# Second attention: score products behind the turning in every step, idle products there left out

## What was changed

In every step up to 29 the score products of step s+2 now stand behind the turning of step s, where they stood only from step 26 on. That puts them in front of the value products of the same step, since `pv(s)` is the first thing of the next turn of the loop. The idle products of steps 17 to 24, and the function that issues them, are gone.

```diff
-            def busy_heads(n):
-                pe.wait_ge(lo_done, T_AO2 * 2 + 1)
-                at = 2 * (T_AO2 % 4) % 4 * HALF
-                for _ in range(n):
-                    pe.matmul(ps[4][:, 2 * P:4 * P], W_hi[:, at:at + P], W_hi[:, at:at + 2 * P], start=True, stop=True)
...
-                if 16 < s <= 24:
-                    busy_heads(4)
                 if s > 16:
                     pv(s - 1)
                 if s == 16:
                     pe.wait_ge(head_var, 5)
-                if s < 26:
-                    qk(s + 2)
                 turn_probs(s)
                 if s > 27:
                     spread(s)
-                if 26 <= s < 30:
+                if s < 30:
                     qk(s + 2)
```

## What the kernel has to compute

```
def block_fn(args):                      # one block of 128 queries
    ...
    _, sel = lax.top_k(score, topk)      # keys kept for each query
    ...
    logits = jnp.einsum('bqgrd,bqkgd->bqgrk', qg, kg) * scale
    logits = jnp.where(sel_ok[:, :, None, None, :], logits, -1e30)
    p = jax.nn.softmax(logits, axis=-1)
    o = jnp.einsum('bqgrk,bqkgd->bqgrd', p, vg)
```

## Baseline

| | us |
|---|---|
| median of 3 runs | 1719.19 |
| lowest and highest | 1718.7 and 1719.66 |
| the profiled execution | 1717.94 |
| its span, first to last instruction | 1716.2 |
| the 16 steps of the second attention in it | about 660 to 753 |

### One profiled run, no edit

One profiled execution on the slowest core, in us unless ns is written; L12 is line 12 of the kernel. 1 busy time (PEld: TensorE's weight loads), 2 busy tenths in 40 slices (PEclk: granted clock), 3 DMA queues, 4 the chain that ended last, 5 costly groups with the idle time before them and its releaser, 6 DMA issues.

```text
span 1716.2 us, 23299 instructions
## 1 busy us (share of the span) xinstructions
PE 1684.2 (98%) x7891; PEld 1340.9 (78%) x7891; DVE 1015.8 (59%) x2004; ACT 702.6 (41%) x1329; POOL 76.8 (4%) x62
## 2 busy tenths in 40 slices
PE   9999999999999998889999999999999999999999
PEld 7788777778887776567888888887888788888887
DVE  7579776667667698736655553466454633333334
ACT  5365676643343336743333323234223433332322
POOL 0020000000000182100000000000000000000000
PEclk9999999999999999999999999999999999999999
DMA  6232444445531120011555553352233233332333
GB/s 256 62 110 82 168 148 148 150 154 196 193 110 52 60 74 26 1 37 62 201 189 192 190 201 108 129 182 91 88 104 97 80 98 97 95 101 88 97 98 111
DMA packets 56776, 202.84 MB, mean 118 GB/s; under 512 B 6576, under 2 KB 6704, under 8 KB 56560
## 3 DMA queue, kind: packets, MB, share of 16 engines
q1 hardware_dynamic: 56688, 201.68, 35.5%
HBM read 198.38 MB, written 2.10 MB: 117 GB/s over the span
## 4 chain that ended last, share of the span: by engine, by line
PE 89%; DVE 6%; ACT 2%; issue 1%; DMA 1%; SPq 0%; DVEq 0%; ACTq 0%
PE bank L482 26%; PE bank L484 25%; PE bank L483 25%; PE bank L609 2%; PE bank L664 2%; PE bank L643 2%; PE bank L525 1%; PE bank L526 1%; DVE WORK L2003 1%; DVE SM L2002 1%; PE bank L540 1%; DVE W_lo L1476 1%; DVE SB L2086 1%; PE bank L528 1%; PE bank L531 1%
## 5 line engine op out<-in xcount | busy, mean ns | idle before, releaser
L482 PE MATMUL bank<-H_hi,W_hi 128*128 128x512 f32 x1336 | 533.6, 399 | 2.0 <-DVE W_lo L1476 1.0
L483 PE MATMUL bank<-H_lo,W_hi 128*128 128x512 f32 x1336 | 520.6, 390 | 0.0
L484 PE MATMUL bank<-H_hi,W_lo 128*128 128x512 f32 x1336 | 520.5, 390 | 0.0
L1476 DVE TENSOR_TENSOR W_lo<-RAW,W_hi 128x512 fp32r<-128x512 f32 x538 | 353.5, 696 | 173.2 <-ACT W_hi L961 156.8
L961 ACT ACTIVATE W_hi<-RAW 128x512 fp32r<-128x512 f32 x538 | 317.3, 625 | 265.4 <-PE bank L484 236.2
L482 PEld LDWEIGHTS bank<-H_hi,W_hi 128*128 128x128 f32 x1336 | 250.8, 188 | 71.3 <-issue 16.8
L483 PEld LDWEIGHTS bank<-H_lo,W_hi 128*128 128x128 f32 x1336 | 251.0, 188 | 54.7 <-issue 4.8
L484 PEld LDWEIGHTS bank<-H_hi,W_lo 128*128 128x128 f32 x1336 | 250.8, 188 | 53.1
L484 PE MATMUL bank<-A_hi,W_lo 128*128 128x512 f32 x352 | 137.0, 389 | 0.0
L483 PE MATMUL bank<-A_lo,W_hi 128*128 128x512 f32 x352 | 136.9, 389 | 0.0
L482 PE MATMUL bank<-A_hi,W_hi 128*128 128x512 f32 x352 | 136.9, 389 | 0.0
(11 more groups left out here) (272 smaller groups left out, 2069.1 us busy)
## 6 DMA issues: line engine op xcount, KB each, us to landing
RAW<-weights SPq DMA_DIRECT2D x269, 512.0 KB, 3.7
AW<-ada SPq DMA_DIRECT2D x100, 512.0 KB, 3.7
X<-x_t SPq DMA_DIRECT2D x4, 512.0 KB, 6.3
y_t<-X SPq DMA_DIRECT2D x8, 256.0 KB, 2.0
LW<-lru_w SPq DMA_DIRECT2D x1, 1024.0 KB, 12.4
QX<-QR SPq DMA_DIRECT2D x40, 16.0 KB
CROW<-crow SPq DMA_DIRECT2D x1, 512.0 KB, 10.4
ROPE<-rope SPq DMA_DIRECT2D x1, 512.0 KB, 13.2
```

The costliest lines, as they stand in the source:

```text
L482: pe.matmul(dst, wh, ch(hi, k), start=(k == 0), stop=False)
L483: pe.matmul(dst, wh, ch(lo, k), start=False, stop=False)
L484: mm = pe.matmul(dst, wl, ch(hi, k), start=False, stop=(k == chunks - 1))
L1476: dve.tensor_tensor(W_lo[:, w], RAW[:, c:c + HALF], W_hi[:, w], ALU.subtract).then_inc(lo_done, 1)
```

## Expected

No engine fills the middle stretch; the waits between DVE, ACT and PE decide, with DVE gapless from score(23) to score(26). Step shifts rise to +0.76 and end at +0.3 us: 1719.19 + 0.3 = 1719.5 us, range 1716.8 to 1722.5.

## Timing with the edit

The edit hardly moved the run time (+0.16%).

The changed kernel takes 1720.61 us (median of 12 runs, 1717.91 to 1721.59), the kernel before in the same session 1717.97 (12 runs, 1714.56 to 1719.66). The ratio is 1.0016 with an interval of 1.0008 to 1.0023: slower by 2.6 us (3.1 by the means), which is under the 0.2% that counted here as no change. The 1719.19 shown for the kernel before came from three runs; twelve gave 1717.97, and three more sets of 33 to 35 runs gave medians of 1718.08 to 1718.53. Against those the forecast meant a loss of 0.3 us. It was 2.6.

The account below looks back on a forecast made before the run.

Parts of the forecast that it names:

- the likeliest case: Whole kernel: the shifts of the new order sum to +0.3 us, giving 1719.5 us; 67 in 100.
- The mechanism of the order: Steps 17 to 25: score products start behind the turning, so score comes 0.43 to 0.86 us later against it when DVE waits.
- rival C: Steps 17 to 25: longer TensorE pauses without idle products lower the clock; 1725.7 us if throughout, 1722.6 with half; 16 in 100.
- its likelier form: Rival C with half of the low clock from step 17 to 25: 1722.6 us.
- Rival A: Low-clock stretch at 716.1, around the last products of step 28: it goes, a gain of 1.6 us, 1717.9; 11 in 100.
- Rival B: DVE's five waits of score: all go, as score starts when the turning ends; gain 2.4 us, 1716.8; 6 in 100.
- the 0.43: Step 17: score(19), with 128 keys, starts 0.43 us later against the turning than before.
- the 0.3 that I had given back: Step 17: the turning comes 0.3 us earlier, between nothing and 0.44, leaving score(19) at +0.12.
- Removing the idle products gives nothing: Steps 17 to 24: idle products, some 5.8 us of PE, lie in a wait that ACT's copy ends; no gain by itself.
- The score products fit into the gap: Ahead of the value products: 1.14 us of score products in gaps of 1.70 (step 18) and 1.10 (step 20).
- `score(20)` to `score(22)` wait for the score products: Steps 18 to 20 on DVE: waits end on score products, not the turning; scores come +0.76, +0.67 and about +0.5 us.
- `y_scaled(25)` within half a microsecond of 709: Step 25 on DVE: y_scaled(25) stays within half a microsecond of its 709 us, with a shift of +0.3.

Follow-up runs that it names:

- e6: The changed kernel with eight idle products directly ahead of the spreading of step 16; 1718.97 us, ratio 1.0005 to the kernel before.
- e12: The changed kernel with eight idle products ahead of the spreading of step 16 and six behind the value products of steps 16 to 18; 1715.72 us, ratio 0.9989.
- e4: The kernel before, with the new order and no idle products from step 20 on only; 1717.59 us, ratio 0.9992.
- e3: The changed kernel with four idle products put back behind the value products and ahead of the spreading, steps 17 to 24; 1719.75 us, ratio 1.0011.
- e7: The kernel before with eight idle products added ahead of the spreading of step 16, order unchanged; 1717.67 us, ratio 0.9999.
- e9: e4 with eight idle products ahead of the spreading of step 16 and ten behind the wait in step 28's score products; 1719.60 us, ratio 1.0009.
- e11: e4 with eight idle products ahead of the spreading of step 16; 1716.57 us, ratio 0.9989 to the kernel before.
- e1: The kernel before without its idle products, nothing moved; 1719.05 us, ratio 1.0010.
- e2: The changed kernel with four idle products put back behind the score products and ahead of the value products, steps 17 to 24; 1721.41 us, ratio 1.0020.
- e5: The kernel before, with the new order and no idle products in steps 16 to 19 only; 1720.36 us, ratio 1.0016.
- e10: e4 with the last score product of step 28 in a bank of its own, so that it need not wait; 1714.96 us, ratio 0.9985.

## Afterwards

### Why the prediction was right or wrong

The time fell within the range and on the side of "within 0.2%". That says little for the likeliest case: the range was 5.7 us wide and took in two rivals and part of the third, and the carried-over start of 1719.19 lay 1.2 us too high. The mechanism of the order was right in most steps. The size was not: the likeliest case said +0.3 us, the measured difference is +2.6. The step that failed is that the likeliest case put the clock at nothing, and left it to rival C with 16 in 100.

**The failing term.** The clock's charge was 0 in the sum and, by the line, 2.2 us in the runs (mean clock 0.9930 against 0.9947). I counted what each engine waits for, and for TensorE "waits anyway" was worth nothing. I had looked at steps 17 to 25 and at the gap ahead of the value products. One place that I missed was ahead of them: step 16. `qk(18)` stood between `qk(17)` and the spreading of step 16, where TensorE waits for the first reciprocals. Moved behind the turning, it left 2.54 us of standing still. The move of that step was in the diff, and the prediction doesn't speak of it. It is not the only place: with this pause filled the clock was still 0.9945 (e6), and it took the pauses behind the value products as well to bring it to 0.9963 (e12).

**Rival C** had the mechanism and half the place. "Behind `pv(17)` until the spreading" is the pause of 1.61 us. The price in its likelier form was 3.1 us beyond the forecast; the runs gave 2.3 beyond it. (That form, 1722.6, lies 0.1 outside the range of 1722.5 that was said to take it in.) What it had wrong: the low clock would last in steps of two and three key blocks, with half a microsecond or more lost in each. e4 showed that the steps from 20 on lose nothing, and in the profile after the clock is 1.00 from 676.4 on. With two key blocks the first half of the turning stands ahead of the spreading, so the pause behind the value products is shorter there.

**Rival A** took place too, in the profiled execution. The low stretch at 716 is gone; twelve value products take 1.51 us for 2.70 and eight transposes 1.09 for 1.54. It was priced at 1.6 us, and the lag went from 3.1 to 1.5 between `pv(26)` and `pv(27)`. The change did not bring that about in any way shown here: the pause ahead of it is there as before (1.75 us at 718.31), and with the same pause e3, e6, e7, e9 and e11 have a low stretch at that place in their profiles and e1, e2, e4, e5 and e12 have none. A and C are not alternatives, as I had set them up: both are the same clock, and a time can hold a gain from one and a loss from the other. **Rival B** did not come: the waits of `score` grew from 2.4 to 4.6 us.

**The order, step by step.** e12 and e7 both have fillers and run at the full clock from `pv(17)` to `pv(25)`; one has the new order, the other the old. Their distances from one `pv` to the next, from the traces, against the forecast:

| from, to | e7, us | e12, us | difference | forecast |
|---|---|---|---|---|
| `pv(17)` to `pv(18)` | 4.25 | 4.93 | +0.68 | +0.12 |
| `pv(18)` to `pv(19)` | 4.10 | 4.69 | +0.59 | +0.64 |
| `pv(19)` to `pv(20)` | 4.25 | 4.25 | 0 | -0.09 |
| `pv(20)` to `pv(24)` | 21.42 | 21.41 | 0 | 0 |
| `pv(24)` to `pv(25)` | 5.99 | 5.54 | -0.45 | -0.37 |

Four of five are right within 0.1 us. The first is not. e6, whose order is the new one too and which has no filler behind the value products, has the same distances within 0.02 us, so they are not the work of e12's fillers. `score(19)` is later against its turning by 0.46 (666.40 to 667.65 in e12, 665.65 to 666.44 before), as the 0.43 said; but the 0.3 that I had given back for an earlier turning is not there: the spreading ahead of it waits for `y_scaled(16)`, 0.69 us in the kernel after at 666.04, and the score products that went from in front of it went out of that wait. The order costs 0.8 us from step 17 to 25, not 0.3. Over the whole run it cannot be told from that: the changed kernel lies 0.1 beside the line and e12 0.5, each with a third of a microsecond either way. How the order alone moves steps 16 and 17 at the full clock no run showed: with the new order the clock was low there in every profile.

**The smaller steps.** Removing the idle products gives nothing: right (e1, beside the line 0.3 +-0.23, on the side of a loss). The score products fit into the gap ahead of the value products: right, the wait for the copies fell from 5.7 to 3.7 us. `score(20)` to `score(22)` wait for the score products: right, 1.23, 0.80 and 0.80. No wait from `score(23)` to `score(26)`: right. `y_scaled(25)` within half a microsecond of 709: wrong, it is at 712.62; the lag of 3.4 us by `pv(19)` had come first. The time from the products' start to the first `score`, taken as 0.84 for 256 keys, is 0.87 at the full clock (677.77 to 678.64 in the kernel after).

**What stays open.** The clock of a single execution varies with no change in the program, so no single profile shows what a pause costs: e5 lost as much as the whole change with one low stretch fewer in its profile. That the pauses of steps 16 to 19 in the new order cause the lower clock is shown by the means over 11 or 12 runs each (after 0.9930, e6 0.9945, e12 0.9963, each step with an uncertainty of 0.0010). How much of the 2.2 us belongs to the pause ahead of step 16 and how much to those behind the value products is known only so far: filling the first gave back 0.0015 of clock, filling the others beside it another 0.0018. Not all of that is loss undone, since the filler in the first pause raised the clock in the old order too (e7, 0.0011), and 0.9963 is above the kernel before. Whether e7's higher clock was worth less than the line says (it lies 0.8 +-0.3 beside it) because the low stretch at 661 is cheap, or because its fillers cost something, no run tells. And the changed order and the missing idle products were not separated within steps 16 to 19.

### What to carry to other kernels

When instructions move on TensorE, look at what was standing in every pause before, also in the first step of a loop; an operation off the path may be what keeps the clock up. A filler belongs in front of the wait that makes the pause and must be shorter than it: behind the wait it is added to the path (e9), and behind other work that has already filled the gap it pushes the next (e2). Better than filling a pause is to take it away: a bank of its own for one head's score products gave about 1.8 us with the clock taken out (e10).

### What the runs showed of the hardware that I had not expected

The same program took between 1714.4 and 1720.8 us in 35 runs, and the granted clock explains most of it: 1.26 us for each 0.001 of the mean. In the profiles the low stretches of the attention are 3.4, 6.8 or 10.2 us long. Such a stretch followed or began within a pause of one to three microseconds in some executions and not in others: the 1.75 us in step 28 are in e4 and in e9 alike, with a low stretch from its end on in e9 (715.2) and none in e4. A question of 0.2% can therefore not be settled with three runs: their median of the kernel before was 1.2 us off the median of twelve, and that of 33 to 35 runs moved by 0.2 us from set to set, 0.45 in all.

The change of shape on TensorE shows in single rows. From the start of the turning to that of the score products it is 0.58 us (672.26 to 672.84 after) where nothing waits, and to idle products of full height it was 0.41. The Trainium skill, page "TensorEngine Tiling (Array Packing)", section "Key Properties", says that a change of the tiling mode drains the engine; the trace is in line with it, with a difference of 0.17 us between the two rows. No run changed the shape alone.
